# A decoder layer on eight cores: two more places for weights, a new order of their transfers, and smaller products

**Profiler page.** One profiled execution on the slowest core, in us unless ns is written; L12 is line 12 of the kernel. 1 busy time (PEld: TensorE's weight loads), 2 busy tenths in 40 slices (PEclk: granted clock), 3 DMA queues, 4 the chain that ended last, 5 costly groups with the idle time before them and its releaser, 6 DMA issues.

```text
span 234.1 us, 3870 instructions; the slowest of 8 cores (230.4 to 234.1 us)
## 1 busy us (share of the span) xinstructions
PE 220.7 (94%) x1613; PEld 161.0 (69%) x1613; DVE 120.3 (51%) x190; ACT 77.6 (33%) x153; POOL 24.8 (11%) x38
## 2 busy tenths in 40 slices
PE   8699999999999999999999999999999999997683
PEld 7599878997787333378697966875666666864451
DVE  3299659972835487986985234222356324520001
ACT  4587552515320383299714041222101110100002
POOL 1030008990000080000000000000000000000000
PEclk9979999999999999999999999999999999999999
DMA  7999999999999999999999999999999999999951
GB/s 144 279 340 317 329 349 326 336 270 272 329 326 335 269 274 346 342 333 337 328 339 308 349 323 346 340 319 353 337 342 326 322 351 323 336 342 319 344 194 46
DMA packets 11826, 72.79 MB, mean 311 GB/s; under 512 B 1440, under 2 KB 1952, under 8 KB 4000
## 3 DMA queue, kind: packets, MB, share of 16 engines
q1 hardware_dynamic: 11520, 72.36, 94.7%
q10 hardware_dynamic: 288, 0.18, 0.3%
HBM read 72.27 MB, written 0.26 MB: 310 GB/s over the span
## 4 chain that ended last, share of the span: by engine, by line
PE 77%; DMA 15%; DVE 3%; ACT 3%; issue 0%; SPq 0%; DVEq 0%; ACTq 0%
PE ps L719 15%; DMA w_raw<-stream 12%; PE ps L367 11%; PE ps L368 10%; PE ps L369 10%; PE ps L389 8%; PE ps L400 6%; DMA x_t<-x 3%; PE ps L643 2%; PE ps L431 2%; PE ps L607 1%; PE ps L577 1%; DVE probs L1165 1%; ACT probs L868 1%; PE ps L586 1%; PE ps L633 1%
## 5 line engine op out<-in xcount | busy, mean ns | idle before, releaser
L719 PE MATMUL ps<-w_raw,h_f 128*64 128x256 f32 (+1 forms) x384 | 39.7, 363 | 0.0
L719 PEld LDWEIGHTS ps<-w_raw,h_f 128*64 128x64 f32 x384 | 25.9, 137 | 11.9 <-issue 1.0
L1028 DVE TENSOR_TENSOR w_lo<-w_raw,w_hi 128x336 fp32r<-128x336 f32 (+3 forms) x20 | 21.3, 1072 | 9.6 <-ACT w_hi L799 9.5
L747 PE MATMUL ps<-w_raw,f_t 128*64 128x256 f32 x176 | 20.8, 383 | 4.8 <-DMA w_raw<-stream 4.8
L367 PE MATMUL ps<-w_hi,h_hi 128*128 128x336 f32 x64 | 21.4, 334 | 2.3 <-DVE w_lo L1028 2.3
L799 ACT ACTIVATE w_hi<-w_raw 128x336 fp32r<-128x336 f32 (+3 forms) x20 | 18.4, 932 | 12.9 <-PE ps L369 12.1
L747 PEld LDWEIGHTS ps<-w_raw,f_t 128*64 128x64 f32 x176 | 12.8, 136 | 12.2 <-issue 5.8
L369 PE MATMUL ps<-w_hi,h_lo 128*128 128x336 f32 x64 | 20.9, 327 | 0.0
L368 PE MATMUL ps<-w_lo,h_hi 128*128 128x336 f32 x64 | 20.9, 327 | 0.0
L389 PE MATMUL ps<-w_raw,h_own 128*64 128x512 f32 (+1 forms) x96 | 18.5, 527 | 0.0
L367 PEld LDWEIGHTS ps<-w_hi,h_hi 128*128 128x128 f32 x64 | 12.6, 197 | 2.9 <-DVE w_lo L1028 2.8
(11 more groups left out here) (235 smaller groups left out, 396.6 us busy)
## 6 DMA issues: line engine op xcount, KB each, us to landing
w_raw<-stream SPq DMA_DIRECT2D x60, 1024.0 KB, 16.2
w_raw<-stream SPq DMA_DIRECT2D x3, 672.0 KB, 18.0
x_t<-x SPq DMA_DIRECT2D x3, 512.0 KB, 9.1
w_raw<-stream SPq DMA_DIRECT2D x3, 512.0 KB, 30.8
mem_t<-mem SPq DMA_DIRECT2D x1, 1024.0 KB, 24.9
w_raw<-stream SPq DMA_DIRECT2D x1, 768.0 KB, 28.6
x_t<-x SPq DMA_DIRECT2D x2, 256.0 KB, 4.5
w_kv<-ukv SPq DMA_DIRECT2D x1, 512.0 KB, 22.4
```

Source lines behind the costliest of these rows:

```text
L719: last = pe.matmul(ps[b % 2][side * OWN:(side + 1) * OWN, 256 * m:256 * m + n], h_f[:, k, :], w[:, c:c + n], start=k == 0 and m == 0, stop ...
L747: return pe.matmul(ps[5 + part][side * OWN:(side + 1) * OWN, 0:256], f_t[:, first + kk, :], w_raw[SLOT[u]][:, c:c + 256], start=False, sto ...
L1028: dve.tensor_tensor(w_lo[SLOT[u]][:, part], w_raw[SLOT[u]][:, part], fl(w_hi[HI_SLOT[s]][:, part]), ALU.subtract).then_inc(lo_ok, 1)
```

**Timings so far.**

| what | value |
|---|---|
| time, median of three runs | 233.7 us (232.14 to 233.95) |
| the profiled execution | 235.85 us, span of its slowest core 234.1 us |
| spans of the eight cores | 230.4 to 234.1 us |
| TensorE (PE) busy | 220.7 us, 94% of the span |
| TensorE's weight load (PEld) busy | 161.0 us, 69% |
| VectorE (DVE) / ScalarE (ACT) / GpSimd (POOL) busy | 120.3 / 77.6 / 24.8 us |
| weight transfers' queue (q1) | 72.36 MB, 94.7% of 16 engines' span |
| idle of TensorE before L747 (FFN down products) | 4.8 us, for weights |
| idle of TensorE before L367 (split products) | 2.3 us, for the low part of the weights |
| chain that ended last, by engine | PE 77%, DMA 15%, DVE 3%, ACT 3% |

**Reference program.**

```python
h = rms_norm(x, g_mix)
c_q, c_kv, k_r, sb_q, sb_k, sb_v, gate_a, gate_b = jnp.split(h @ w_in, split_points, axis=-1)
# latent attention: q from c_q, keys and values from rms_norm(c_kv) @ w_ukv, rope on 32 columns
o_a = blocked_attend(mla_block, q_a, k_a, v_a)
# stick-breaking: exp(log_beta + suffix) @ v, strictly causal
o_b = blocked_attend(stick_breaking_block, sb_q, sb_k, sb_v)
merged = (sigmoid(gate_a + b_gate[0]) * (o_a @ w_a_proj)
          + sigmoid(gate_b + b_gate[1]) * (o_b @ w_b_proj))
x = x + merged @ w_o
xq = rms_norm(x, g_x) @ w_xq                   # 4 heads of 128
xkv = rms_norm(mem, g_mem) @ w_xkv             # 256 memory tokens
x = x + (softmax(xq @ xk.T / sqrt(128)) @ xv) @ w_xo
hf = rms_norm(x, g_ffn)
x = x + (silu(hf @ w_gate) * (hf @ w_up)) @ w_down     # 2816 hidden
return rms_norm(x, g_final)
```

**Patch.**

- The first k tile of x is multiplied product by product: high by high for all four token tiles, then low part of x by high part of w, then high by low (`first_tile`).
- The sums of squares of x come from one product with ones as the stationary operand, which leaves them in a row on all partitions; 1/rms is worked out there over 128 x 512, and the column form `rs_tok` is taken from it by four masked reductions on VectorE. The four transposes and the copy that made the row are gone.
- The values products of stick-breaking and of cross attention are cut into tiles of 64 output rows (and 64 columns in stick-breaking), so that no halves are worked out in vain.
- The final gain is turned to rows in the cross attention stage, and the hidden rows of the FFN are turned two blocks at a time.

```diff
--- before.py
+++ after.py
@@ -79,18 +79,19 @@
 
 HI_SLOT = (0, 1, 0, 1, 0, 0, 0, 0, 0, 0)
 
-RING, S_X, S_M, S_H, S_C, S_Q, S_B, S_P, S_HH, S_V, S_HIGH, S_FIRST, S_A, S_HI, S_MEM, SLOTS = (
-    7, 7, 8, 9, 10, 12, 13, 14, 15, 17, 18, 19, 20, 21, 22, 23)
-SLOT = (list(range(S_H)) + [0, S_HIGH, S_FIRST, 1, 2, 3, 4, 5, S_M, 6, S_X, 0, S_HH, S_HH + 1, S_C]
-        + [1, 2, 3, 4, S_H, 5, S_C + 1, S_B, S_Q, 6])
-CYCLE = [0, S_A, S_P, S_V, S_HH, S_HH + 1, S_C, 1, 2, 3, 4, 5, S_C + 1, S_HI, S_MEM, S_B, S_Q, 6]
+RING, S_X, S_M, S_H, S_C, S_Q, S_B, S_P, S_HH, S_V, S_HIGH, S_FIRST, S_A, S_HI, S_MEM, S_N, SLOTS = (
+    7, 7, 8, 9, 10, 12, 13, 14, 15, 17, 18, 19, 20, 21, 22, 23, 25)
+SLOT = (list(range(S_H)) + [0, S_HIGH, S_FIRST, 1, 2, 3, 4, 5, S_M, 6, S_X, S_N, S_N + 1, 0, S_HH, S_HH + 1]
+        + [S_C, 1, 2, S_H, 3, 4, 5, S_C + 1, S_B, S_Q, 6])
+CYCLE = [S_N, S_A, S_P, S_V, S_N + 1, 0, S_HH, S_HH + 1, S_C, 1, 2, 3, 4, 5, S_HI, S_MEM, S_C + 1, S_B, S_Q, 6]
+SCRATCH = 512
 SLOT += [CYCLE[n % len(CYCLE)] for n in range(U_END - len(SLOT))]
 TURN = [SLOT[:u + 1].count(SLOT[u]) for u in range(U_END)]
 
 
 def build(nc, x, mem, small, ukv, stream, out):
     with ExitStack() as ctx:
-        arena0 = 16512
+        arena0 = SCRATCH + 128
         at = [arena0]
 
         def sb_at(name, shape, dt, off):
@@ -201,9 +202,10 @@
             off = region(8 * KB)
             w_raw.append(sb_at(f"w_raw{s}", [P, 2048], F32, off))
             w_lo.append(sb_at(f"w_lo{s}", [P, 2048], F32R, off))
+        more = [region(8 * KB) for _ in range(2)]
         assert c1 - c0 >= 24 * KB
         spare = [slot_x, slot_m, slot_h, c0, c0 + 8 * KB, c0 + 16 * KB, b0, a0 + 8 * KB, a0 + 16 * KB, a0 + 24 * KB, b0 + 8 * KB,
-                 h0 + 8 * KB, slot_first, a0, h0, mem0]
+                 h0 + 8 * KB, slot_first, a0, h0, mem0, *more]
         assert RING + len(spare) == SLOTS
         w_raw += [sb_at(f"w_raw{RING + n}", [P, 2048], F32, off) for n, off in enumerate(spare)]
         w_lo += [sb_at(f"w_lo{RING + n}", [P, 2048], F32R, off) for n, off in enumerate(spare)]
...
@@ -351,7 +353,7 @@
             x_chunk(4)
             unit(U_SBK1)
             unit(U_CQ)
-            for u in [*range(U_VB, U_G), U_G + 1, U_G + 2, U_G, *range(U_G + 3, U_END)]:
+            for u in [*range(U_VB, U_G), *range(U_G + 1, U_G + 5), U_G, U_G + 5, U_G + 6, U_XK, U_A, U_G + 7, *range(U_A + 1, U_END)]:
                 unit(u)
 
                 if u == U_SBQ:
@@ -431,14 +433,31 @@
                     last = pe.transpose(ps[bank][:, tok(k)], row[:, tok(k)], ident[:, :])
                 return last
 
+            def first_tile(w_h, w_l):
+
+                pe.wait_ge(h_hi_ok, 1)
+                pe.wait_ge(hi_ok, 1)
+                for t in range(NT):
+                    pe.matmul(ps[t][:, 0:VC], h_hi[:, 0, tok(t)], w_h, start=True, stop=False)
+                pe.wait_ge(h_ok, 1)
+                for t in range(NT):
+                    pe.matmul(ps[t][:, 0:VC], h_lo[:, 0, tok(t)], w_h, start=False, stop=False)
+                pe.wait_ge(lo_ok, 1)
+                for t in range(NT):
+                    pe.matmul(ps[t][:, 0:VC], h_hi[:, 0, tok(t)], w_l, start=False, stop=False)
+
             def values(s, first):
 
                 u = SPLIT[s]
                 for kk in range(4):
-                    pe.wait_ge(lo_ok, split_count(s, kk * PIECES[s] // 4))
+                    if kk or not first or s:
+                        pe.wait_ge(lo_ok, split_count(s, kk * PIECES[s] // 4))
                     k = (s if first else s - 3) * 4 + kk
+                    c = slice(kk * VC, (kk + 1) * VC)
+                    if first and k == 0:
+                        first_tile(w_hi[HI_SLOT[s]][:, c], w_lo[SLOT[u]][:, c])
+                        continue
                     pe.wait_ge(h_ok, k + 1)
-                    c = slice(kk * VC, (kk + 1) * VC)
                     for t in range(NT):
                         if not first and k == 0:
                             pe.wait_ge(c_raw_ok, t + 1)
@@ -458,9 +477,7 @@
             values(1, True)
             pe.wait_ge(pool_const, 1)
             pe.wait_ge(x_sum_ok, 1)
-            for t in range(NT):
-                last = pe.matmul(ps[7][:, t:t + 1], x_sq[:, 0, tok(t)], ones[:, 0:1], start=True, stop=True)
-            last.then_inc(stat_mm, 1)
+            pe.matmul(ps[7][:, :], ones[:, :], x_sq[:, 0, :], start=True, stop=True).then_inc(stat_mm, 1)
             for half in range(2):
                 last = pe.matmul(ps[6][half * OWN:(half + 1) * OWN, 0:1], x_sq[:, 0, 0:OWN], ones[:, 0:1], start=True, stop=True)
             last.then_inc(stat_mm, 1)
@@ -477,12 +494,7 @@
             sb_keys(2, 0, 4)
             pe.wait_ge(h_own_ok, 1)
             pe.wait_ge(rs_ok, 1)
-
-            for t in range(NT):
-                last = pe.transpose(ps[5][:, tok(t)], rs_tok[:, t:t + 1].to_broadcast([P, P]), ident[:, :])
-            last.then_inc(rs_row_mm, 1)
             by_depth(U_CQ, h_own, 7, QR, 0, KD)
-            pe.wait_ge(rs_row_ok, 1)
             sb_keys(2, 1, 5)
             pe.wait_ge(cq_row_ok, 1)
             flip(7, act_row[0], 2).then_inc(cq_mm, 1)
@@ -640,8 +652,12 @@
                 for i in (2 * g, 2 * g + 1):
                     pe.wait_ge((at_act_ok, at_dve_ok)[i % 2], g + 1)
                     for t in range(NT):
-                        last = pe.matmul(ps[bank][:, tok(i % 2)], sbv[:, t, tok(i)], stick_t[:, i, tok(t)],
-                                         start=t == 0 and i % 2 == 0, stop=True, skip_group_check=True)
+                        for half in range(2):
+                            r = slice(half * OWN, (half + 1) * OWN)
+                            head = slice((2 * i + half) * OWN, (2 * i + half + 1) * OWN)
+                            last = pe.matmul(ps[bank][r, i % 2 * OWN:(i % 2 + 1) * OWN], sbv[:, t, head],
+                                             stick_t[:, i, t * P + half * OWN:t * P + (half + 1) * OWN],
+                                             start=t == 0 and i % 2 == 0, stop=True, skip_group_check=True)
                 last.then_inc(pvb_mm, 1)
             values_product(0, 6)
             flip_part(1, 0, 5)
@@ -653,7 +669,7 @@
             values_product(1, 2)
             mem_values(7, 7, 8, 8)
             pe.wait_ge(m_a_ok, 2)
-            two_units(U_B, ob_t, lambda j: (ob_ok, 2 * j + 2), (0, 1), 0, True, lambda: None)
+            two_units(U_B, ob_t, lambda j: (ob_ok, j + 1), (0, 1), 0, True, lambda: None)
             mem_keys(8, 5, 0, 10)
             pe.wait_ge(xv_ok, 1)
             flip_part(2, 0, 7)
@@ -683,6 +699,11 @@
                 last = pe.matmul(ps[2][half_of(h), h % 2 * MEM:(h % 2 + 1) * MEM], xq_t[:, h, :], xk[:, h, :], start=True, stop=True)
             last.then_inc(xs_mm, 1)
             mem_values(9, 3, 7, 7)
+            pe.wait_ge(rs_ok, 6)
+            pe.wait_ge(gain_ok, 1)
+            for k in range(4):
+                last = pe.transpose(ps[7][:, tok(k)], gain_end[:, 2 * k:2 * k + 2, :], ident[:, :])
+            last.then_inc(gain_mm, 1)
             pe.wait_ge(xp_ok, 2)
             for h in range(2):
                 for j in range(2):
@@ -694,9 +715,12 @@
                 pe.wait_ge(xv_ok, g + 1)
                 for h in (2 * g, 2 * g + 1):
                     for j in range(2):
-                        last = pe.matmul(ps[bank][:, h % 2 * OWN:(h % 2 + 1) * OWN], xv[:, j, tok(h)], xp_t[:, 2 * (h % 2) + j, half_of(h)],
-                                         start=j == 0, stop=j == 1)
+                        for half in range(2):
+                            dims = slice((2 * h + half) * OWN, (2 * h + half + 1) * OWN)
+                            last = pe.matmul(ps[bank][half * OWN:(half + 1) * OWN, h % 2 * OWN:(h % 2 + 1) * OWN], xv[:, j, dims],
+                                             xp_t[:, 2 * (h % 2) + j, half_of(h)], start=j == 0, stop=j == 1)
                 last.then_inc(xpv_mm, 1)
+            pe.wait_ge(gain_row_ok, 1)
             two_units(U_XO, xout_t, lambda j: (xout_ok, j + 1), (5, 6), 0, True, lambda: flip_part(4, 0, 7))
 
 
@@ -723,24 +747,23 @@
                 kts = 1024 // FN[b]
                 for j in range(KD // kts):
                     pe.wait_ge(h_f_ok, (j * kts + kts - 1) // 4 + 1)
+                    if b >= 2 and j == 0:
+                        pe.wait_ge(f_row_ok, b - 1)
                     hidden(U_F + 4 * b + j, b, j * kts)
                     if b + j == 0:
                         flip_part(4, 1, 2)
                     if b == 0 and j == 3:
                         row_sums(3, 2)
-                    if b and j == (2 if b < NFB - 1 else 1):
+                    if b in (2, 4) and j == 2:
+                        turn(b - 2)
                         turn(b - 1)
-                    if b == 1 and j == 1:
+                    if b == 2 and j == 2:
                         pe.wait_ge(x3_ok, 2)
                         for part in range(2):
```

(33 more changed lines are left out.)

**Forecast.** The stream of weights was taken to bound the end: 3.5 us in the dips, perhaps 1 us at their edges, about 1 us off, put at 3.2 us gained, giving 230.6 us, range 228.6 to 232.8.

**Outcome.** The kernel now needs 1.0% less time.

| | before | after |
|---|---|---|
| time, median | 233.82 us (232.14 to 234.00, 4 runs) | 231.06 us (230.65 to 231.44, 4 runs) |
| ratio, 95% interval | | 0.9898 (0.9849 to 0.9946) |
| the profiled execution / span of its slowest core | 235.85 / 234.1 us (core 3) | 230.99 / 229.2 us (core 0) |
| spans of the eight cores | 230.4 to 234.1 us | 227.0 to 229.2 us |
| TensorE busy, slowest core | 220.7 us | 216.5 us |

The kernel is 2.8 us faster, 1.0%. The profiled execution of before stands 2.0 us above its median and that of after on it, so the two traces lie 4.9 us apart and show the effect too large. About 1 us of that gap arose before 46 us: 299 GB/s there in the mean of the eight cores before, and 306 after.

A forecast was written before the change was run, and what follows sets the result against it.

The forecast's parts named there:

- The stream of weights bounds the end: Last stage: matmuls wait 4.8 us for weights, so bytes arriving sooner move the end; DMA runs at 334 GB/s from 92 us.
- Two dips, at 50 to 58 and at 76 to 84 us, worth 3.5 us and some at the edges, of which 3.2 us come back: Weight transfers at 250 to 272 GB/s against 334: 3.5 us missing, perhaps 1 us more at edges; 3.2 us gained.
- 1 us off for a new dip near 96 us: The transfer into S_H still waits for all gates and may leave a shallower dip; about 1 us taken off the gain.
- The order fills the first dip, the places the second: U_G+3 and U_G+4 go ahead of the 22.0 us wait, two units more before U_SBK2's; both dips should mostly fill.
- Some 2 us of TensorE time, which only keeps it ahead: Two values products of 1.98 us may halve, four transposes go, first products start sooner: some 2 us, only keeping ahead of stream.
- The gain's transposes, the wider square root, the four reductions and the paired turns are hidden: Transposes move to cross attention, square root and reductions sit under first keys, paired turns under FFN hidden products; no time given.
- The strongest way to the other side: Memory shared among eight cores sets the rate, or held buffers do, so dips only move: 234.5 us; no separate chance given.

**Why the prediction was right, and which terms were off.**

**The main cause.** The time fell from 233.82 to 231.06 us because the weight transfers no longer slow down in the first 90 us. Two more places for weights, with the transfers' new order and every product left as it was, took 230.42 us against 232.42 us on the same chip, ratio 0.991 (0.9882 to 0.9937), nearly the 0.9898 of the whole change. All the changed products without the places and the order took 232.74 us, ratio 1.0016 (0.9989 to 1.0042). In the mean of the eight cores, 46 to 92 us ran at 312 GB/s before, at 317 with the products alone, and at 336 to 338 with places and order, with or without the products; from 92 us on all of them ran at 335 to 340.

**"The stream of weights bounds the end": right.** The chain that ended last closes with a transfer that lands at 227.4 us before and at 224.1 us after. The rate behind the dips, in 92 to 128 us, is the same on both slowest cores, 334 GB/s, so the transfers are no faster; they lose less. The means of the eight cores in 92 to 200 us, with all eight reading, were 335 to 340 GB/s in every kernel. The Trainium skill (DMA: Bandwidth & Descriptors, Specifications) puts the share of one core in the memory's rate at about 358 GB/s; these rates lie below it. It is not only the rate that sets the end: ahead of the last landing after, 4 us passed at a DMA share of 0.08, and what sets that tail is not shown.

**"Two dips, at 50 to 58 and at 76 to 84 us, worth 3.5 us and some at the edges, of which 3.2 us come back": right in kind, 0.4 us too large against the 2.8 us measured.** On the core it was read from, the rates of 258, 272, 264 and 250 GB/s turned into 344, 328, 317 and 330 on the slowest core of after. But the dips were sized on the slowest core of an execution that took 235.85 us, 2 us above the median. Their depth differs between the cores of that execution: in 46 to 62 us, core 3 moved 286 GB/s and core 5 moved 326. Over 46 to 92 us, core 3 lost 4.7 us against 335 GB/s, edges included, and the eight cores 3.1 us in the mean. Core 3 was also the one core whose granted clock had fallen early on (0.66 in 10 to 15 us). A term read there stands for a bad case. The sum itself does not close either: 3.5 us, some 1 us at the edges and 1 us taken off make 3.5 us, and 3.2 us was used.

**"1 us off for a new dip near 96 us": mis-sized on the slowest core, right on one whose clock had fallen.** After the change the slowest core moved 344 and 352 GB/s in 92 to 100 us and 320 in 100 to 104 us. Against 334 that is 4 x (334 - 320) / 334 = 0.17 us, and over 46 to 92 us nothing was missing in the mean of the eight cores (336 GB/s). The discount made up for the sizing above, by luck. The dip does open on cores whose TensorE is late: on core 4 of the same execution, the one core whose granted clock had fallen to 0.66 in 10 to 15 us, 96 to 100 us ran at 244 GB/s:

```profile
96.00:100.00 4.00, 4.00 (x25) 1.67 (x23) 3.96 (x7) 1.71 (x3) 0.00 (x0) 1.00 0.72 244
```

That is 4 x (334 - 244) / 334 = 1.1 us. With places and order alone, the two cores with such a fall moved 147 and 166 GB/s there, and one of them was the slowest.

**"The order fills the first dip, the places the second": true of the rates, but not two gains that add.** The new order without the places filled the first dip (338 GB/s at 50 to 58 us on core 2) and gained nothing, ratio 0.9999 (0.9972 to 1.0025). The units sent ahead came out of the same stock, and at 70 to 74 us the queue ran dry: 178 GB/s at a DMA share of 0.57. Places without the new order filled the second dip, kept the first (285 GB/s at 50 to 54 us), and gave 0.9937 (0.9915 to 0.9959). Over 46 to 92 us the mean of the eight cores was 313 GB/s with the order alone, against 312 before and 327 with the places alone. What counted here is how many bytes can be sent before the next place comes free, and only the places raised that. Whether the order adds to the places isn't resolved: 0.991 against 0.9937, with intervals that overlap.

**"Some 2 us of TensorE time, which only keeps it ahead": right while the places are old, and 0.4 to 0.9 us too small.** TensorE came to the first hidden product of the FFN at 159.2 to 160.9 us before and at 156.8 to 158.3 us after, 2.9 us sooner in the mean; between two kernels with the old places on one chip, old products and new, it was 2.4 us. Three values products were shortened, and not two of 1.98 us: those of stick-breaking from 1.98 and 1.79 us to 0.93 and 1.08 us, that of cross attention from 1.98 to 1.35 us. With the old places nothing came of it: with the products alone changed, TensorE waited 3.8 to 6.0 us for weights at the end on each core. What I had not seen is how close TensorE's own bound lies: with the new places and the old products five of eight cores never waited for weights at the end, and core 0 ended with TensorE never waiting for a transfer, at a span of 226.1 us. With the new products as well, each core waits 3.4 to 6.0 us again. The spans differ little, though: on a chip where both ran, on dies at the full clock, places and order took the mean span of a core from 229.1 to 227.3 us, and the products beside them to 227.1 us. So either saving alone is soon used up by the other bound. Whether the products give a few tenths of a per cent beside the places stays open.

**"The gain's transposes, the wider square root, the four reductions and the paired turns are hidden":** no run had one of them alone. In the trace of after no wait of TensorE on the slowest core is for them; its waits there are the 6.0 us for weights, 1.4 us for the low part of the weights, and three of 1.0 us and less, which before had as well.

**The strongest way to the other side** was that the rate is shared among the cores and the dips would only move. It would have ended at 234.5 us, a figure for which no working was given. They did move when only the order was changed, but for want of places: with places and order, 46 to 92 us ran at 338 GB/s in the mean of the eight cores and 92 to 200 us at 335, as before, so the memory that the cores share had room for it.

**What to carry to other kernels.**

Read the GB/s column by stage and not the DMA share: in the dips of this kernel, behind a long wait of the queue, the share was 0.91 to 1.06 and the rate 250 to 285 GB/s where 335 were to be had. Such a dip early in a kernel whose end hangs on the stream costs about its full length at the end (3.1 us were missing, 2.8 us came back). Here it was cured by places that let more be sent before the next release; a new order over the same places only moved the dip. Before pricing a saving in TensorE or in the stream, see how far the other one's bound lies behind, and size a dip on several cores of an execution near the median.

**What the runs showed of the hardware.**

The granted clock of TensorE was 0.66 in the mean of 10 to 15 us on one or two cores of some executions, of the kernel before, the changed kernel and kernels between them: that is a part of the stretch at 1.2 and the rest at 2.4 GHz. TensorE's wait at the second k tile of x, and the windows of that core (granted clock third from the end), for core 4 of the changed kernel:

```profile
PE ps L369 <- DVE w_lo L1054: 2.4, 1, 2.4
```

```profile
5.00:10.00 5.00, 2.80 (x21) 2.52 (x19) 2.35 (x5) 2.86 (x7) 0.72 (x2) 1.00 0.92 262
10.00:15.00 5.00, 4.84 (x21) 4.84 (x22) 4.41 (x8) 4.00 (x9) 0.32 (x1) 0.66 1.02 322
15.00:20.00 5.00, 5.00 (x34) 5.00 (x34) 4.71 (x9) 5.00 (x11) 0.96 (x2) 1.00 0.97 340
```

Before it fell the engine had waited 2.4 us in one piece for the low part of the weights. Core 0 of the same execution had waited 1.4 us in two pieces, the longer 0.9 us, and kept 1.00. With places and order alone the two cores that fell (waits of 2.5 and 2.6 us in one piece) came to the first hidden product at 161.4 and 161.2 us, the other six at 159.2 to 160.1 us, so I estimate the cost at 1 to 2 us of TensorE time; the slowest core of that execution, 229.4 us, was one of the two. In the changed kernel, where TensorE waits for weights at the end anyhow, core 4 ended at 228.5 us, inside the range of the others, though its transfers dipped to 244 GB/s at 96 to 100 us.
